# The order of the side rounds in the recurrent scan of a hybrid backbone step

### What is the reference?

```python
def rwkv7_scan(r, w, k, v, kk, b, s0):
    def step(S, inp):
        r_t, w_t, k_t, v_t, kk_t, b_t = inp
        sa = -jnp.einsum('bhij,bhj->bhi', S, kk_t)
        S = S * w_t[:, :, None, :] + sa[..., :, None] * b_t[..., None, :] + v_t[..., :, None] * k_t[..., None, :]
        return S, jnp.einsum('bhij,bhj->bhi', S, r_t)
    ...
for d in range(2):
    w_log = -jax.nn.softplus(-(p['rwkv_w0'][d] + w_lora @ p['rwkv_w_up'][d])) - 0.5
    decay = to_heads(jnp.exp(-jnp.exp(w_log)), RWKV_HEADS)
    a = jax.nn.sigmoid(p['rwkv_a0'][d] + a_low @ p['rwkv_a_up'][d])
    k_rep = to_heads(k * (1.0 + (a - 1.0) * p['rwkv_ka']), RWKV_HEADS)
    b_rem = kk * to_heads(a, RWKV_HEADS)
    ...
    y_d, s_d = rwkv7_scan(*seqs, st_rwkv[:, d])
```

### What was edited?

The order of rounds in the fourth bank changes from solve, z, tok, av, tail, cum, cross to solve, z, cum, tok, tail, av, cross, and the three engines' lists change with it. On TensorE the sums of the next unit go ahead of power 2, tok goes behind power 2, the tail of the unit before ahead of power 3, and a and the values of the next unit behind power 3, directly ahead of the first merge. On ScalarE the exponentials go behind power 1, and tok behind power 2. On VectorE the unit before is finished ahead of the third addition of a power, and the keys of the next unit come behind the start of the state.

```diff
--- before.py
+++ after.py
@@ -712,7 +712,7 @@
 HALF_C = 2 * P
 HEADS = [(h, h // 2, slice(64 * (h % 2), 64 * (h % 2) + 64), 2 * (h % 2) + h // 2) for h in range(4)]
 BLOCKS = (slice(0, HD), slice(HD, P))
-SIDES = "solve z tok av tail cum cross".split()
+SIDES = "solve z cum tok tail av cross".split()
 
 
 def scan_units(layer):
@@ -1052,30 +1052,29 @@
                         power(u, d, 1)
                     for d in range(2):
                         key_products(u, d, 1, True)
+                    if more:
+                        for d in range(2):
+                            cum_round(u + 1, d)
+                    for d in range(2):
+                        power(u, d, 2)
+                    for d in range(2):
+                        remove_products(u, d, False)
                     for d in range(2):
                         tok_round(u, d)
                     for d in range(2):
-                        power(u, d, 2)
-                    for d in range(2):
-                        remove_products(u, d, False)
+                        remove_products(u, d, True)
+                    if u:
+                        for d in range(2):
+                            tail_round(u - 1, d)
+                    for d in range(2):
+                        power(u, d, 3)
                     if more:
                         for d in range(2):
                             a_round(u + 1, d)
-                    for d in range(2):
-                        remove_products(u, d, True)
-                    if more:
                         for d in range(2):
                             v_round(u + 1, d)
                     for d in range(2):
-                        power(u, d, 3)
-                    if u:
-                        for d in range(2):
-                            tail_round(u - 1, d)
-                    for d in range(2):
                         merge_first(u, d, 0)
-                    if more:
-                        for d in range(2):
-                            cum_round(u + 1, d)
                     for d in range(2):
                         merge_second(u, d, 0)
                     cross_part(u, 0, 1)
@@ -1183,18 +1182,18 @@
                             rate(u + 1, d)
                     for d in range(2):
                         keep_power(u, d, 1)
+                    if more:
+                        for d in range(2):
+                            exponents(u + 1, d)
+                    for d in range(2):
+                        keep_power(u, d, 2)
                     for d in range(2):
                         keep_tok(u, d)
-                    for d in range(2):
-                        keep_power(u, d, 2)
                     if more:
                         for d in range(2):
                             keep_av(u + 1, d)
                     for d in range(2):
                         keep_merge(u, d, 0)
-                    if more:
-                        for d in range(2):
-                            exponents(u + 1, d)
                     for k in (1, 2):
                         for d in range(2):
                             keep_merge(u, d, k)
@@ -1354,18 +1353,19 @@
                         add_power(u, d, 2)
                     for d in range(2):
                         mask_removed(u, d)
+                    if u:
+                        for d in range(2):
+                            finish_unit(u - 1, d)
                     for d in range(2):
                         add_power(u, d, 3)
+                    if u:
+                        for d in range(2):
+                            dve.wait_ge(S("state_done", d), u)
+                    for d in range(2):
+                        start_state(u, d)
                     if more:
                         for d in range(2):
                             keys(u + 1, d)
-                    if u:
-                        for d in range(2):
-                            finish_unit(u - 1, d)
-                        for d in range(2):
-                            dve.wait_ge(S("state_done", d), u)
-                    for d in range(2):
-                        start_state(u, d)
                     for d in range(2):
                         merge(u, d, 0)
                     ch.sync()
```

More of the change, by code:

```diff
@@ L1054, in _ @@
                         key_products(u, d, 1, True)
-                    for d in range(2):
-                        tok_round(u, d)
+                    if more:
+                        for d in range(2):
+                            cum_round(u + 1, d)
                     for d in range(2):
@@ L1060, in _ @@
                         remove_products(u, d, False)
-                    if more:
-                        for d in range(2):
-                            a_round(u + 1, d)
+                    for d in range(2):
+                        tok_round(u, d)
                     for d in range(2):
                         remove_products(u, d, True)
-                    if more:
-                        for d in range(2):
-                            v_round(u + 1, d)
-                    for d in range(2):
-                        power(u, d, 3)
                     if u:
@@ L1074, in _ @@
                     for d in range(2):
-                        merge_first(u, d, 0)
+                        power(u, d, 3)
                     if more:
                         for d in range(2):
-                            cum_round(u + 1, d)
+                            a_round(u + 1, d)
+                        for d in range(2):
+                            v_round(u + 1, d)
+                    for d in range(2):
+                        merge_first(u, d, 0)
                     for d in range(2):
@@ L1356, in _ @@
                         mask_removed(u, d)
-                    for d in range(2):
-                        add_power(u, d, 3)
-                    if more:
-                        for d in range(2):
-                            keys(u + 1, d)
                     if u:
@@ L1364, in _ @@
                             finish_unit(u - 1, d)
+                    for d in range(2):
+                        add_power(u, d, 3)
+                    if u:
                         for d in range(2):
@@ L1368, in _ @@
                         start_state(u, d)
+                    if more:
+                        for d in range(2):
+                            keys(u + 1, d)
                     for d in range(2):
```

### Where does the old version spend its time?

The page is one execution under the profiler, slowest core; times in us unless marked ns, Lnnn a source line. Parts: engine busy times, 40 slices in busy tenths (PEclk is TensorE's granted clock), DMA queues, the critical chain, the costliest instruction groups (busy, mean ns, idle before and its releaser), DMA issues. The chain is left out here.

```text
span 3362.6 us, 55224 instructions; the slowest of 8 cores (3331.2 to 3362.6 us)
## 1 busy us (share of the span) xinstructions
PE 2806.6 (83%) x22212; PEld 2335.8 (69%) x22212; DVE 1941.3 (58%) x3933; ACT 1010.6 (30%) x1854; POOL 931.3 (28%) x734
## 2 busy tenths in 40 slices
PE   5998999775789383999999999995797997644997
PEld 1897888652689383988998898881697886442443
DVE  2642555555259993777777777774652455436333
ACT  1343443211223152333333333330443442101111
POOL 0331100222335183333333232223432011103331
PEclk8998999877899697999999999997888998677999
DMA  5730000031235147799999999965740000235997
GB/s 162 256 102 19 3 3 3 9 113 56 89 96 156 50 188 258 259 307 313 303 307 305 301 305 307 307 218 188 253 139 19 3 3 9 100 126 170 339 338 278
DMA packets 153129, 568.25 MB, mean 169 GB/s; under 512 B 16168, under 2 KB 63400, under 8 KB 129322
## 3 DMA queue, kind: packets, MB, share of 16 engines
q1 hardware_dynamic: 101900, 332.97, 30.8%
q0 software_dynamic: 49680, 227.04, 19.1%
q10 hardware_dynamic: 1296, 4.72, 0.4%
HBM read 525.32 MB, written 39.35 MB: 168 GB/s over the span
## 5 line engine op out<-in xcount | busy, mean ns | idle before, releaser
L2406 PE MATMUL PS<-hh,uh 128*128 128x384 f32 x768 | 259.8, 338 | 48.6 <-DVE ul L2493 48.6
L2406 PE MATMUL PS<-hh,ul 128*128 128x384 f32 x768 | 259.5, 338 | 0.0
L2406 PE MATMUL PS<-hl,uh 128*128 128x384 f32 x768 | 259.1, 337 | 0.0
L2581 POOL DMA_INDIRECT x_ring<-pu,x_index x128 | 165.2, 1291 | 313.4 <-DVE x_dot L2608 294.5
L2500 DVE TENSOR_TENSOR vl<-v,vh 128x1024 fp32r<-128x1024 f32 x128 | 156.8, 1225 | 149.0 <-ACT vh L2442 149.0
L2417 PE MATMUL PS<-vh,wh 128*128 128x512 f32 x768 | 238.3, 391 | 2.4 <-DVE wl L2520 2.4
L2417 PE MATMUL PS<-vh,wl 128*128 128x512 f32 x768 | 237.6, 391 | 0.0
L2417 PE MATMUL PS<-vl,wh 128*128 128x512 f32 x768 | 237.5, 390 | 0.0
L2581 POOL DMA_INDIRECT x_ring<-pv,x_index x128 | 140.6, 1099 | 323.6 <-DVE ffn L2614 286.6
L2689 DVE CUSTOM_DVE_ANT_0 x_ring<-x_ring,PS 128x1024 f32<-128x1024 f32 x88 | 107.5, 1221 | 164.2 <-DMA x_ring<-puv,x_index 153.8
L480 POOL TENSOR_TENSOR w_lo<-w_raw,w_hi 128x1024 fp32r<-128x1024 f32 (+2 forms) x48 | 141.6, 2952 | 211.4 <-ACT w_hi L551 211.4
(11 more groups left out here) (481 smaller groups left out, 7005.0 us busy)
## 6 DMA issues: line engine op xcount, KB each, us to landing
v<-pv SPq DMA_DIRECT2D x32, 2048.0 KB, 13.8
wm<-w_mod SPq DMA_DIRECT2D x48, 1024.0 KB, 7.7
u<-ut SPq DMA_DIRECT2D x96, 512.0 KB, 17.3
wts<-Wt SPq DMA_DIRECT2D x6, 4096.0 KB, 12.0
g<-wts SPq DMA_DIRECT2D x32, 768.0 KB, 22.2
w_raw<-w_ch SPq DMA_DIRECT2D x36, 512.0 KB, 5.2
k_u<-ut SPq DMA_DIRECT2D x32, 512.0 KB, 4.0
w_raw<-w_tm SPq DMA_DIRECT2D x10, 1024.0 KB, 5.7
```

The source lines that it names most:

```text
L2406: mm = pe.matmul(PS[:, 6 + h % 2, 0:TD], wt[:, h % 2, k, :], x[:, k, 0:TD], start=(n == 0), stop=(n == 3 * KC - 1))
L2581: pool.indirect_dma_start(W["ring"][:, b, :], None, D["pu" if n < P else "pv"], where).then_inc(W["row_loaded"][b], 16)
```

### How long did it take before?

| | |
|---|---|
| time, median of 3 runs | 3365.97 us (3358.8 to 3567.29) |
| time of the profiled execution | 3364.36 us |
| its span on the slowest core | 3362.6 us |
| TensorE matmul busy, whole span | 2806.6 us (83%) |
| a steady unit, 372.90 to 410.50 us: length | 37.60 us |
| matmul, VectorE, ScalarE busy in it | 37.00, 19.83, 17.83 us |
| granted TensorE clock in it | 1.00 |

### Did it help?

Run time went up by 3.6%.

| | before | after |
|---|---|---|
| time, median | 3366.8 us | 3491.87 us (3468.22 to 3501.88, 4 runs) |
| ratio, 95% interval | | 1.0356 (1.0273 to 1.0439) |
| time of the profiled execution | 3364.36 us | 3468.22 us |
| its span on the slowest core | 3362.6 us | 3466.4 us |
| the scan of layer 1, granted clock | 311.6 us, 0.98 | 370.1 us, 0.83 |

The change makes the kernel 3.6% slower.

What follows compares the result with a forecast made beforehand. The prediction took TensorE as nearly always busy (37.0 of a unit's 37.6 us), with short chains through ScalarE at each merge ending late. It added 12 x 1.35 = 16 us to the kernel before: 3381 us, from 3361 to 3394 us.

Steps and rivals of the forecast that it cites:

- the values' handling on ScalarE: On ScalarE ahead of the first merge's copies: 3.2 us for both directions, ending about 397.6, with the copies only then.
- each unit would be longer by 1.35 us: At the first merge: the cross part starts near 399.5, which is 1.35 us later per unit.
- the sums' move alone: On TensorE, sums (1.16 us) leave the first merge's gap: alone, the cross part comes near 398.0 against 398.15 before.
- the moved tail and its VectorE work: On TensorE and VectorE: they end just ahead of the merge's first product and cost nothing.
- 12 units times the added length: In the two layers' scans: about 12 of 14 units have a next unit and filled pipeline; 12 x 1.35 = 16 us.
- The range and the chances: Whole kernel: 3361 to 3394 us; faster by over 2% 0.01, within 2% 0.97, slower by over 2% 0.02.
- 2% would take 4.8 us in every unit: Whole kernel: the reason given for the small chances of a change over 2%, as 4.8 us per unit would be needed.

### Why was the prediction wrong?

The main cause of the measured loss is TensorE's clock. The change makes TensorE stand idle for 1.60 us once in each of 12 units of the scan, because ScalarE does the next unit's values first and the merge's copies, which TensorE needs, only then. Behind most of these stretches (10 of the 12) the granted clock falls from 1.00 (2.4 GHz) to 0.50 (1.2 GHz) for 20 us and more. By my estimate 88 of the 106 us by which the scans grew are work done at half clock; the idle stretches at full clock, 1.5 us in each of 12 units, make only 18 us. The number that shows it: with six products that nobody reads put into the idle stretch, and every wait left in place, the kernel took 3372 and 3377 us instead of 3482 us (the kernel before took 3356 us beside the first and 3366 us beside the second), and the granted clock in the two scans went back from 0.83 and 0.78 to 0.98 and 0.96. With three such products it took 3376 us, a ratio of 1.0060 (0.9991 to 1.0129) against 1.0356 for the change.

The prediction said 3381 us (3361 to 3394), a difference within 2%, and gave slower by over 2% a chance of 0.02. Point by point:

- That the values' handling on ScalarE, 3.2 us for both directions, would land directly ahead of the merge's copies and hold them up: right. It ran from 467.4 to 470.6 us, while TensorE's first product was done and the second waited.
- That each unit would be longer by 1.35 us: nearly right. A unit that kept its clock took 39.07 us against 37.57 us, 1.50 us more, of which the idle stretch is 1.60 us; the early sums and the exponentials out of the way give a little back (0.2 us, see the next point).
- That the sums' move alone gains little, 0.15 us per unit: right. With the sums early and the values where they were, a unit took 37.37 us instead of 37.57 us.
- That the moved tail and its VectorE work cost nothing: right for the 12 units. In the last unit of each layer, which has no next values, TensorE waited 0.8 us for VectorE ahead of the merge, once per layer, which it did not in the kernel before; the prediction left this small term out.
- That 12 units times the added length is the whole sum, 16 us: this step failed. It priced an idle stretch of TensorE by its own length and put what the clock would cost at nothing. The sum fits a kernel whose clock holds, and the one with six unread products is such a one: its two runs lie 12 us over the mean and 18 us over the median of the kernel before on the same chip, and its scans took 561.1 instead of 549.5 us. In the real one most stretches were followed by half speed for the next 20 us or more, in units of 48.1 and 49.6 us: 88 us that the sum did not have.
- The range and the chances came from that same sum, so they left no room for it. The argument that 2% would take 4.8 us in every unit was correct arithmetic, and the units did lose up to 12 us. A sign stood in the trace of the kernel before: in a steady unit matrix products filled 37.0 of the 37.6 us and the granted clock was 1.00, while early in the second layer's scan, where waits of 0.65, 0.48 and 0.64 us ended within some 9 us, the clock fell to 0.50 for 13 us.

Rivals that the runs ruled out. The new order of the side rounds is not what costs: the kernel before, with nothing but a pause of 2.1 us on TensorE in each unit, took 3481 us, with a clock of 0.81 and 0.75 in the two scans. Nor is it the gap that the early sums left between the two products of the merge: with the early sums and the values in their old place the runs took 3354 and 3390 us, and with the late values and the sums in their old place 3465 us. And the loss doesn't hang on that one place: with ScalarE's merge copies put ahead of the values the wait moved to the cross part, 1.47 us behind a table load of 1.28 us, and the kernel took 3466 us.

The Trainium skill tells of a like case in "TensorE: Matmul & The Clock Gate", section "A second HAM failure mode: psum-queue depth-cycling": a bf16 kernel whose TensorE is idle for short times between groups of matmuls, often enough that the clock swings between half and full rate. This case's traces agree in kind, in fp32: here one stretch of 1.60 us in a unit of 39 us was enough at 5 of 7 stretches of the first layer's scan, and at the other two the clock kept 1.00.

What stays open: why a stretch of 1.60 us lowered the clock in most units and not in all, and why a first pause of 2.48 us did not. In the first layer a stretch of 0.74 us in each unit held the clock all 7 times, and one of 1.27 us (with a second of 0.51 us close by) never did; no length between these was run. Nor is 0.74 us a safe length, since the three waits of 0.65 us and less early in the second layer, close together, were followed by a fall.

### What carries over to other kernels?

In a stretch where TensorE is busy nearly all the time at full clock, look at each new wait of TensorE first as a threat to the clock, and only then as a delay: here 1.6 us of idleness cost about 9 us per unit in all, while three or six useless products in the same place left a unit at its 39.1 us of full clock and saved about 100 us in the kernel. When work of a side engine is moved, ask what TensorE does while that engine is at it: 3.2 us on ScalarE were free while TensorE did the last power and the tail, and dear directly ahead of a copy that TensorE needs. And a table load is part of what moves: put behind the copies instead of into ScalarE's free time, its 1.28 us became a wait of 1.47 us.

### What did the runs show of the hardware?

The fall comes fast and the return, mostly, slowly. In the changed kernel, behind the wait of 1.60 us that ended at 323.9 us the granted clock was 0.50 within half a microsecond, and it was back at 1.00 only about 24 us later, though TensorE was busy nearly all the while. At the other four stretches with a fall in that scan it came 1.4 to 1.7 us behind the wait and lasted 20 to 24 us. It is no fixed time: with only the values late, three of the seven falls behind the stretches of that scan lasted 3 to 7 us. I had not expected idle stretches of 1.6 us to lower the clock at all. Behind the fall the merge's product took 1.87 us instead of 1.12 us, not twice as long, and a unit with 24 us at half clock was 10.5 us longer, not 12; that fits an estimated 88 us, and not 103, for 205 us more at half clock.
